# Expert slots: ranks that follow each other placed eight partitions apart

### Which function is being tuned?

```python
pe = jax.nn.softmax(le[rows, g_sel], axis=-1)
top_w, top_i = lax.top_k(pe, TOP_K)
top_w = top_w / jnp.sum(top_w, axis=-1, keepdims=True) * pg_sel
eid = g_sel[:, None] * EXP_PER_GROUP + top_i
gate = jnp.sum(jax.nn.one_hot(eid, N_EXPERTS, dtype=jnp.float32) * top_w[..., None], axis=1)
hid = jax.nn.silu(jnp.einsum('nd,edf->nef', hf, w1)) * jnp.einsum('nd,edf->nef', hf, w3)
hid = hid * gate[..., None].astype(hid.dtype)
y = jnp.einsum('nef,efd->nd', hid, w2)
```

### What does the change do?

The constant row holds, for each column (slot), the rank that the slot takes. It was 0, 1, 2, ... 63 for each half of 64 columns. Now columns 0 to 7 hold 0, 8, 16, ... 56, columns 8 to 15 hold 1, 9, 17, ... 57, and so on: rank k stands in slot 8 * (k % 8) + k // 8 of its half. No instruction is added, taken away or moved.

```diff
     late = np.zeros((P, L_ALL), np.float32)
-    late[:, L_SLOT:L_SLOT + P] = np.arange(P) % SLOTS
+    late[:, L_SLOT:L_SLOT + P] = 8 * (np.arange(P) % 8) + np.arange(P) % SLOTS // 8
     late[:, L_FOLD:L_FOLD + 36] = (r[:, None] % 64 == np.arange(36)[None, :])
```

### Where does the old version spend its time?

The page is one execution under the profiler, slowest core; times in us unless marked ns, Lnnn a source line. Parts: engine busy times, 40 slices in busy tenths (PEclk is TensorE's granted clock), DMA queues, the critical chain, the costliest instruction groups (busy, mean ns, idle before and its releaser), DMA issues.

```text
span 858.5 us, 13770 instructions
## 1 busy us (share of the span) xinstructions
PE 714.1 (83%) x5329; PEld 586.5 (68%) x5329; DVE 347.3 (40%) x539; ACT 270.1 (31%) x490; POOL 102.1 (12%) x161
## 2 busy tenths in 40 slices
PE   0798888899799799999988999736998888788770
PEld 0487777788599798999987999634654554545440
DVE  0656555556534334333442356541233113213225
ACT  1454455454335254444544442300111011101100
POOL 2011111111000001010010000010011100100014
PEclk9899999999899899999999999857999999999985
DMA  9966466555643666452315443499899999999805
GB/s 323 321 167 197 132 181 176 174 172 175 195 152 111 175 172 226 118 139 63 110 44 163 147 133 113 165 424 416 324 418 417 418 418 418 417 417 419 332 17 183
DMA packets 131176, 199.17 MB, mean 232 GB/s; under 512 B 11688, under 2 KB 113464, under 8 KB 117816
## 3 DMA queue, kind: packets, MB, share of 16 engines
q1 hardware_dynamic: 123032, 185.63, 61.1%
q0 software_dynamic: 6208, 11.02, 3.6%
q10 hardware_dynamic: 1888, 1.86, 0.7%
HBM read 193.47 MB, written 16.55 MB: 245 GB/s over the span
## 4 chain that ended last, share of the span: by engine, by line
PE 52%; issue 22%; ACT 9%; DVE 8%; DVEq 3%; POOL 2%; POOLq 2%; ACTq 1%; DMA 0%
PE ps L551 29%; PE ps L546 6%; PE ps L548 6%; PE ps L547 6%; ACT w_hi L1069 3%; DVE w_lo L1365 2%; ACT probs L1151 1%; PE ps L948 1%; PE ps L952 1%; PE ps L984 1%; ACT probs L1127 1%; DVE amap L1425 1%; DVEq L1450 1%; PE ps L716 1%; DVE ss L1433 1%
## 5 line engine op out<-in xcount | busy, mean ns | idle before, releaser
L551 PE MATMUL ps<-e_w,xgT 128*64 128x256 f32 x1024 | 130.2, 418 | 31.9 <-issue 30.7
L551 PEld LDWEIGHTS ps<-e_w,xgT 128*64 128x64 f32 x1024 | 91.8, 151 | 66.1 <-issue 37.4
L1365 DVE TENSOR_TENSOR w_lo<-raw,w_hi 128x2048 fp32r<-128x2048 f32 (+1 forms) x36 | 100.5, 2793 | 86.2 <-ACT w_hi L1069 86.2
L546 PE MATMUL ps<-hT_hi,w_hi 128*128 128x320 f32 x320 | 102.7, 321 | 5.5 <-DVE w_lo L1365 5.2
L548 PE MATMUL ps<-hT_hi,w_lo 128*128 128x320 f32 x320 | 100.0, 312 | 0.0
L547 PE MATMUL ps<-hT_lo,w_hi 128*128 128x320 f32 x320 | 99.9, 312 | 0.0
L1069 ACT ACTIVATE w_hi<-raw 128x2048 fp32r<-128x2048 f32 (+1 forms) x36 | 83.2, 2310 | 28.5 <-PE ps L548 28.5
L1686 DVE TENSOR_SCALAR h_s<-h_e 128x256 f32<-128x256 f32 x16 | 4.7, 294 | 162.3 <-ACT h_e L1282 162.3
L546 PEld LDWEIGHTS ps<-hT_hi,w_hi 128*128 128x128 f32 x320 | 61.2, 191 | 7.9 <-DVE w_lo L1365 5.5
L547 PEld LDWEIGHTS ps<-hT_lo,w_hi 128*128 128x128 f32 x320 | 61.2, 191 | 0.0
L548 PEld LDWEIGHTS ps<-hT_hi,w_lo 128*128 128x128 f32 x320 | 61.1, 191 | 0.0
(11 more groups left out here) (258 smaller groups left out, 1225.6 us busy)
## 6 DMA issues: line engine op xcount, KB each, us to landing
e_w<-in_w SPq DMA_DIRECT2D x96, 1024.0 KB, 18.3
raw<-in_w_in SPq DMA_DIRECT2D x45, 512.0 KB
ada_late<-in_w_ada SPq DMA_DIRECT2D x16, 1024.0 KB, 5.0
ada_first<-in_w_ada SPq DMA_DIRECT2D x8, 1024.0 KB, 21.3
raw<-in_w_in SPq DMA_DIRECT2D x8, 1024.0 KB
raw<-in_w_oa SPq DMA_DIRECT2D x4, 1024.0 KB
raw<-in_w_ob SPq DMA_DIRECT2D x4, 1024.0 KB
raw<-in_w_out SPq DMA_DIRECT2D x4, 1024.0 KB
```

The source lines that it names most:

```text
L546: nc.tensor.matmul(out, lhs_hi, rhs_hi, start=first, stop=False, skip_group_check=True)
L551: return nc.tensor.matmul(out, lhs, rhs, start=first, stop=last, skip_group_check=True)
L1365: V.tensor_tensor(w_lo[j][:, :, 0:width], raw[j][:, :, 0:width], f32(w_hi[j][:, :, 0:width]), ALU.subtract).then_inc(split_done, 1)
```

### How fast was the old version?

| what | us |
|---|---|
| time, median of 3 (lowest, highest) | 859.41 (856.08, 861.2) |
| profiled execution, its own time | 860.19 |
| profiled execution, its span | 858.5 |
| TensorE busy | 714.1 |
| VectorE busy | 347.3 |
| ScalarE busy | 270.1 |
| GpSimd busy | 102.1 |

### What was expected?

The prediction took DMA to bound the experts' pairs; 0.38 us more per pair on the heaviest engine, over 10 to 12 pairs, made +4 us and nothing else changed: 863.4 us, range 856 to 873.

### What happened to the run time?

The kernel now needs 0.65% more time.

| | us |
|---|---|
| kernel before, median of 11 (lowest, highest) | 858.33 (856.07, 861.93) |
| changed kernel, median of 11 (lowest, highest) | 864.58 (861.75, 867.42) |
| ratio, 95% interval | 1.0065, 1.0044 to 1.0086 |
| profiled execution of the changed kernel, time and span | 865.84, 864.1 |

The change costs 6.25 us by the medians. The page's totals hardly move (TensorE busy 717.0 us, the same 131176 packets and 199.17 MB of DMA), so the time has to be looked for in the stretch of the experts.

What follows compares the result with a forecast made beforehand.

Steps and rivals of the forecast that it cites:

- DMA sets the pace: Experts' pairs: a pair takes 16.24 us with 16 engines full at 418 GB/s; the change acts only through transfers.
- Reading the heaviest engine from the traffic: Experts' pairs: 0.17 MB excess taken as weights fetched ahead, so the heaviest engine has 3.8 rows per transfer, mean 2.5.
- engines of eight neighbours: Rival, gather and scatter: each engine serves eight neighbouring partitions; spreading gains about 0.4 us per pair, some 854.5 us.
- The term that was mis-sized: Gather and scatter: heaviest engine gains about 1.2 rows in each of two transfers, 10 KB, 0.38 us per pair.
- The total: Pairs bound by DMA: 0.38 us per pair over 10 to 12 pairs, +4 us, 863.4 us predicted.
- partitions dealt one by one: Third way, gather and scatter: single partitions dealt to engines in turn would pile 8 rows on one, costing over 10 us.

### Why was the prediction right, and where its size was off?

**What bounds the kernel there.** The prediction said that DMA sets the pace of the experts' pairs and that the change can act only through which DMA engine carries which rows. That held: the instructions and the bytes are the same, the nine middle periods went from 16.25 to 16.95 us, and TensorE's waits ahead of a pair grew (in one pair from 2.32 to 2.92 us, ahead of the nine pairs from 26.7 to 30.6 us in sum).

**The main cause.** The 16 DMA engines each serve two runs of four neighbouring partitions, 32 apart, and partitions eight apart fall only on every second engine. The rows gathered and scattered for an expert thus went to half of the engines, on top of the weights, which the count takes as spread evenly; a pair's weights are there only when the heaviest engine is done. It is shown by the changed kernel's last 10 us of weight traffic (810 to 820 us): DMA share 0.51 and 211 GB/s, which is 8 of 16 engines (8 packets in flight at 180 of 220 instants), where the rate of the kernel before falls in small steps. It is shown again by orders that change nothing but places: with the same step of eight, but the second eight ranks set into the other runs of four, the kernel took 853.34 us beside 859.18 us for the kernel before; with eight ranks piled on one engine before the next got any it took 873.56 us, and ended with 4 engines at work (share 0.25, 107 GB/s). Counted with two runs of four an engine, 32 apart, the heaviest engine has 4.25, 6.88 and 8.00 rows per transfer in the kernel before, the changed one and the piled one (fifth to twelfth pair), which gives periods of 16.34, 17.16 and 17.51 us beside 16.25, 16.95 and 17.50 us measured. The Trainium skill, DMA: Bandwidth & Descriptors, section The descriptor swizzle, gives for one 1 MiB transfer to 128 partitions engine = 8 x (partition / 64) + (partition / 4 mod 8), with quotients rounded down. These runs agree with it for the gather and the scatter together.

**Reading the heaviest engine from the traffic.** From 418 GB/s over a period of 16.24 us, more bytes than a pair has, and from the falling rate at the end, the prediction took 3.8 rows per transfer on the heaviest engine, and so engines of four neighbours rather than eight. The count by experts gives 4.25 in the pairs bound by DMA. This step held, and it decided the sign: with engines of eight neighbours the same change would have levelled the load, from 8.0 rows on the heaviest engine to 3.75.

**The term that was mis-sized.** The prediction put 1.2 more rows per transfer on the heaviest engine, 0.38 us a pair. By the count it is 2.6 rows (4.25 to 6.88), 0.82 us at 26.2 GB/s, or 2.0 rows and 0.62 us if the sixth to fourteenth pair are counted (4.22 to 6.22); the trace shows 0.70 us a pair. The prediction took the mean of 20 tokens an expert. But the pairs bound by DMA are the ones with the large experts: the fifth to twelfth pair have 24.9 tokens an expert on average and experts of up to 34, the others 15.1. And the cost isn't linear: in the old order the heaviest engine has 4 rows for any expert of 4 to 32 tokens, in the new one a quarter of them rounded up, so up to 16 tokens cost nothing and 32 cost 4 rows more.

**The total.** The prediction took 0.38 us over 10 to 12 pairs for +4 us, and the medians show +6.25 us (interval 3.8 to 7.4 us). In the two traces nine periods give +6.34 us; the last gives back 1.46 us (17.03 to 15.57 us) and the stretch behind it 0.61 us. That leaves +4.27 us from the sixth pair to the end; another 1.33 us stood there before the sixth pair. It isn't the change's, as VectorE's first comparison with the constant row was already 1.34 us later (570.33 instead of 568.99 us). So it is in part luck that the sum comes near: a term put at about half its size and a give-back at the end that the prediction didn't have work against each other. Ahead of the last pair TensorE waited 1.08 us instead of 3.11, and its 80 products took 10.56 us instead of 12.25, with a granted clock from 810 to 820 us of 1.00 instead of 0.83. The last two pairs have 11 to 14 tokens an expert, for which the new order puts 3 or 4 rows on an engine and the old one 4; that this is why the end is shorter is argued, not shown.

**The rivals.** Engines of eight neighbours, with a gain to 854.5 us, and partitions dealt one by one, with a loss of over 10 us, are both out. For engines of eight neighbours the order with the second eight ranks in the other runs of four (853.34 us) and the changed one (864.58 us) are the same load. Dealt one by one, the changed order would pile 8.0 rows on the heaviest engine and the order that took 853.34 us 8.0 as well, and the second would not be faster than the kernel before. A rival that the prediction didn't name, engines of two runs of four that lie 64 apart, is out as well: by the count it puts 8.0 rows on the heaviest engine in the kernel before and in the piled one, whose periods are 16.25 and 17.50 us.

**What stays open.** With the gather's rows left out, the order of before took 852.71 us and the changed order 853.19 us, though the nine middle periods still differed by 2.2 us (0.25 us a pair) and half the engines still ended late (share 0.50 from 800 to 810 us); the end gave back 2.3 us, as it gave back 2.1 us with both transfers. So the scatter has a part of 0.25 us in the 0.70 us a pair, and the other 0.45 us goes with the gathered rows. Why it isn't half and half, as the rows are, isn't settled: each figure is of one trace, and a kernel that gathers and doesn't scatter was not run.

### What carries over to other kernels?

When transfers fill the DMA engines, count the bytes of the heaviest engine, not the mean: rows that are left out or small make some partitions lighter than others, and the place of the full ones decides which engine pays. The rate's fall at the end of a long stream tells how uneven the load is: a plateau at half or a quarter of the full rate is that share of the engines. Price a load by the sizes in the stretch that it bounds, and not by the mean of all; and where the order of slots is free, deal ranks over runs of four so that all engines get some before one gets a second share. The gain by that is small beside the loss by a bad order: two such orders took 853.34 and 856.94 us beside 859.18 us for neighbours in order, the second without a certain difference, and the worst took 873.56 us.

### What did the runs show of the hardware that was not expected?

- Engines run far ahead of each other within one queue. With the changed order the light half had finished the weights some 13.5 us before the heavy half (plateau of 202 to 219 GB/s), and in the stretch from 748 to 764.3 us the mean DMA share still was 1.01, beside 1.02 in the kernel before. A full share doesn't say that the load is even.
- An engine left among few busy ones is hardly faster: 26.1 GB/s each with 16 at work, 26.4 with 8, 26.8 with 4.
- A constant row is worth 20 us here: the same instructions and bytes took 853.34, 856.94, 859.18 and 873.56 us beside each other with four orders of the slots.
